# Weight block sums on GpSimd: operations of 512 columns in place of 1024

## The chip, the cores and the metric

The kernel runs on the 8 cores of one Trainium2 chip. Each core computes 2048 of the 16384 positions (2 sequences of 8192), with 512 earlier positions as a halo, and the cores exchange nothing. The metric is device time of the slowest core, in microseconds (us). TensorE multiplies matrices, VectorE and ScalarE do elementwise work, GpSimd does a little of it and issues the weight loads, SyncE issues the transfers of x and of the output.

## The reference

One layer, float32 in and out, D = 1024, inner width of the feed-forward 2816:

```python
x = x + 0.5 * swiglu(rmsnorm(x, ffn1_norm), ffn1_w_gate, ffn1_w_up, ffn1_w_down)
h = rmsnorm(x, mix_norm)
u = h @ w_in                       # 512 pool channels, q, k, v
y_pool = pool_mixer(u[..., :512], pool_w, pool_scale) @ w_branch_pool
y_attn = chunk_attention(q, k, v, rel_bias) @ w_branch_attn
gates = sigmoid(h @ w_gate + b_gate)           # two branches of 1024
x = x + (gates[0] * y_pool + gates[1] * y_attn) @ w_out
x = x + 0.5 * swiglu(rmsnorm(x, ffn2_norm), ffn2_w_gate, ffn2_w_up, ffn2_w_down)
return rmsnorm(x, final_norm)
# swiglu(x, g, u, d) = (silu(x @ g) * (x @ u)) @ d
```

## The kernel before

Activations lie transposed in SBUF, channels on partitions and positions in windows of 512 columns; `xs` holds two windows in float32, `hs` the same two normalised, in bfloat16. Five feed-forward passes and two mixer stages follow one another: pass 0 (halo and second window of the first half, first feed-forward), pass 1 (first window), mixer A, pass 2 (second feed-forward of the first half), pass 3 (first feed-forward of the second half), mixer B, pass 4 (second feed-forward). A pass has an up part (gate and up products, silu, product into `areg`) over 11 weight slots GU of 4096 columns, and a down part over 8 slots DN. A matmul is 128 x 128 weights by 512 columns.

**Paired steps.** In passes 2, 3 and 4 the slots from the third on (9 in each, 27 in all) are not multiplied window by window. `paired` (line 730 on TensorE) computes both windows with seven products of four matmuls for the gate and seven for the up (`w` 0 and 1), 56 matmuls where the plain way has 64, by Strassen's scheme in Winograd's form. For that it needs sums of blocks of the activations, which VectorE forms once a pass (`half_sums`, line 1553, into `th`), and sums of blocks of the weights, which GpSimd forms for each slot (`block_sums`, line 532). A slot has blocks `a[:, j, w, h]` of 512 columns; `j` is the output block, `w` gate or up, `h` the half of the inner dimension. The sums s1, s2 and s4 go to `s` in one of two further slots, and s3 overwrites `a[:, 1, :, 0]`. TensorE takes them in the order m1 m1 m2 m6 m2 m6 m5 m7 m5 m7 m4 m3 m4 m3; m6 reads s2, m5 s1, m7 s3 and m3 s4, first the gate's and then the up's. ScalarE and VectorE take the results out between them.

**Order of the work.** Every engine's program is written out by hand in one order. Engines wait on counts of four semaphores; `GP.did` numbers GpSimd's signals in the order in which they are issued, and `GP.at` gives the number to wait for. `Lean` leaves out a wait for a number that the engine has already waited for on the same semaphore. GpSimd's queue is one order too: `load` (line 523) waits until TensorE has released a ring slot and issues its DMA at 529; in the paired part `stream` (line 548) then forms the sums of the slot loaded one before. At the start of passes 2 and 4 GpSimd first adds the squares of the norm (`sums`, line 561; additions at 568, a cast at 571, a subtraction at 573).

**Neighbours of the sums.** VectorE scales a window into its normalised form with eight operations at line 1451 (`apply`; inputs `xs` and `rtmp`, both in SBUF). In the heads of passes 2, 3 and 4 eight such operations come after the second slot (`after_second`). In pass 2 VectorE also adds, beside its paired work, the squares of a window of the second half (`add_far("G1B0", 20)`, line 1861): five additions at 1477, then a cast at 1481 and a subtraction at 1483, all from SBUF into SBUF. `sum_far("G1B0", 28)` on TensorE (line 1126) waits for that subtraction inside the paired steps, with matmuls at line 635.

Of the kernel before, what the change touches and what calls it, by code (L numbers as in the profile page):

```python
# [10 lines left out]
ALU = mybir.AluOpType  # L11
# [251 lines left out]
def is_summed(k):  # L263
    ph, name = SLOT_LIST[k]
    return ph in PAIRED and name[:2] == "GU" and int(name.split("_")[1]) >= NHEAD
# [43 lines left out]
def build_nc(tables):  # L309
# [11 lines left out]
    with es:  # L321
# [3 lines left out]
        def semaphore(name):  # L325
            return es.enter_context(nc.semaphore(f"s_{name}"))
# [66 lines left out]
        def blocks_of(k):  # L393
            return ring[:, SLOT_AT[k], :].rearrange("p (j w h c) -> p j w h c", j=2, w=2, h=2)

        def summed_of(k):
            return ring[:, SUMS_AT[k], 0:3072].rearrange("p (n w c) -> p n w c", n=3, w=2)
# [24 lines left out]
        def acc_ap(nid):  # L422
            if nid in ("G1A0", "G1B0"):
                return r_ap(0)
            if nid == "G1B1":
                return ftmp[:, 2, :]
            s = half_of(nid)
            if nid[:2] == "G3":
                return areg[:, 16512 + s * 1024:16512 + (s + 1) * 1024].bitcast(F32)
            return ftmp[:, 3 + s, :]  # L430
# [5 lines left out]
        def low_ap(nid):  # L436
            return acc_ap(nid)[:, 0:256].bitcast(BF16)
# [6 lines left out]
        s_mm, s_act, s_dve, s_gps = (semaphore(x) for x in ("matmuls", "act", "dve", "gpsimd"))  # L444
# [14 lines left out]
        GP = Count(s_gps, tables.get("gp"))  # L459
# [59 lines left out]
        def gpsimd_engine(e):  # L519
            q = Lean(e)  # L520
            slots = iter(range(len(SLOT_LIST)))

            def load():
                k = next(slots)
                i = SLOT_AT[k]
                o, size = SLOT_OFF[SLOT_LIST[k][1]]
                if SLOT_FREED_BY[k] >= 0:
                    q.wait_ge(s_mm, MM.at("slot", SLOT_FREED_BY[k]))
                e.dma_start(out=ring[:, i, 0:size], in_=wst[:, o:o + size]).then_inc(s_ring[i], 16)  # L529
                return k  # L530

            def block_sums(k):

                a, s = blocks_of(k), summed_of(k)
                q.wait_ge(s_ring[SLOT_AT[k]], 16 * SLOT_NTH[k])
                q.wait_ge(s_mm, MM.at("slot", SUMS_FREED_BY[k]))
                e.tensor_tensor(out=s[:, 0], in0=a[:, 1, :, 0], in1=a[:, 1, :, 1],  # L537
                                op=ALU.add).then_inc(s_gps, GP.did("s1", k))
                q.wait_ge(s_gps, GP.at("s1", k))
                e.tensor_tensor(out=s[:, 1], in0=s[:, 0], in1=a[:, 0, :, 0],  # L540
                                op=ALU.subtract).then_inc(s_gps, GP.did("s2", k))
                e.tensor_tensor(out=a[:, 1, :, 0], in0=a[:, 0, :, 0], in1=a[:, 1, :, 0],
                                op=ALU.subtract).then_inc(s_gps, GP.did("s3", k))
                q.wait_ge(s_gps, GP.at("s2", k))
                e.tensor_tensor(out=s[:, 2], in0=a[:, 0, :, 1], in1=s[:, 1],
                                op=ALU.subtract).then_inc(s_gps, GP.did("s4", k))

            def stream(last):

                while True:  # L550
                    k = load()
                    if is_summed(k - 1) and is_summed(k - 2):
                        block_sums(k - 1)
                    if is_summed(k) and not is_summed(k - 1):
                        if k == last:
                            return
                        block_sums(k)
                    if k == last:
                        return

            def sums(nid):

                for kc in range(1, 6):
                    i = SQ.of(nid, kc)
                    q.wait_ge(s_act, AC.at("sq", nid, kc))
                    if kc > 1:
                        q.wait_ge(s_gps, GP.at("add", nid, kc - 1))
                    e.tensor_tensor(out=acc_ap(nid), in0=acc_ap(nid), in1=sqt[:, i, :],
                                    op=ALU.add).then_inc(s_gps, GP.did("add", nid, kc))
                q.wait_ge(s_gps, GP.at("add", nid, 5))  # L570
                e.tensor_copy(out=sqt[:, i, :], in_=acc_ap(nid)).then_inc(s_gps, GP.did("high", nid))
                q.wait_ge(s_gps, GP.at("high", nid))
                e.tensor_tensor(out=low_ap(nid), in0=acc_ap(nid), in1=sqt[:, i, :],
                                op=ALU.subtract).then_inc(s_gps, GP.did("low", nid))

            def load_part(k, c, n):

                o = SLOT_OFF[SLOT_LIST[k][1]][0] + 1024 * c
                e.dma_start(out=ring[:, k, 1024 * c:1024 * (c + n)],
                            in_=wst[:, o:o + 1024 * n]).then_inc(s_part[k][c], 16)  # L580

            def load_halo(kp):
                e.dma_start(out=xs[:, 2 * kp:2 * kp + 2, 0:512],
                            in_=xTv[:, 2 * kp:2 * kp + 2, 0:512]).then_inc(s_xh[kp], 16)

            load_halo(0)
            load_part(0, 0, 1)
            for kp in range(1, 4):  # L590
                load_halo(kp)
            for c in range(1, 4):
                load_part(0, c, 1)
            for kp in range(4):
                e.dma_start(out=xs[:, 2 * kp:2 * kp + 2, 512:1024],
                            in_=xTv[:, 2 * kp:2 * kp + 2, 1024:1536]).then_inc(s_xa[kp], 16)
            load_part(1, 0, 1)
            load_part(1, 1, 1)
            load_part(1, 2, 2)
            next(slots)  # L600
            next(slots)
            for w, p in (("A", 2), ("B", 4)):
                stream(SLOT_NO[p, f"GU2_{NHEAD}"])
                for nid in NORM_OUT[w]:
                    sums(nid)
                block_sums(SLOT_NO[p, f"GU2_{NHEAD}"])
            stream(len(SLOT_LIST) - 1)

        def tensor_engine(t):
            q = Lean(t)  # L610
# [7 lines left out]
            def weights(ph, name):  # L618
                k = SLOT_NO[ph, name]
                q.wait_ge(s_ring[SLOT_AT[k]], 16 * SLOT_NTH[k])  # L620
                return k
# [108 lines left out]
            def paired(p, jp, side):  # L730

                k = weights(p, f"GU{PASS_F[p]}_{jp}")
                a, sm = blocks_of(k), summed_of(k)
# [3 lines left out]
                def product(bank, lhs, rhs, start):  # L737
                    for c in range(4):
                        ins = t.matmul(bank_ap(bank), lhs[:, c * 128:(c + 1) * 128], rhs(c),  # L739
                                       start=start and c == 0, stop=c == 3, skip_group_check=True)  # L740
                    return ins
# [18 lines left out]
                def m6(w):  # L760
                    q.wait_ge(s_act, AC.at("t1", p, jp, w))
                    q.wait_ge(s_dve, DV.at("th", p, 1))
                    q.wait_ge(s_gps, GP.at("s2", k))
                    product(w, sm[:, 1, w], lambda c: th[:, 1, c], False).then_inc(s_mm, MM.did("m6", p, jp, w))

                def m5(w):
                    b = next(thirds)
                    by = (DV, ("a", p, j1, 1)) if w else (DV, ("c12", p, jp, 0))
                    emptied(BANK.put(b, ("fifth", p, jp, w), by))
                    q.wait_ge(s_dve, DV.at("th", p, 0))  # L770
                    q.wait_ge(s_gps, GP.at("s1", k))
                    product(b, sm[:, 0, w], lambda c: th[:, 0, c], True).then_inc(s_mm, MM.did("m5", p, jp, w))

                def m7(w):
                    q.wait_ge(s_act, AC.at("t2", p, jp, w))
                    q.wait_ge(s_dve, DV.at("th", p, 3))
                    q.wait_ge(s_gps, GP.at("s3", k))
                    product(w, a[:, 1, w, 0], lambda c: hs[:, c, 512:1024], False).then_inc(s_mm, MM.did("m7", p, jp, w))

                def m4(w):  # L780
# [4 lines left out]
                def m3(w):  # L785
                    b = BANK.of("fifth", p, jp, w)
                    q.wait_ge(s_act, AC.at("t3", p, jp, w))
                    q.wait_ge(s_gps, GP.at("s4", k))
                    product(b, sm[:, 2, w], rows(n1, 4, 1), False).then_inc(s_mm, MM.did("m3", p, jp, w))

                m1(0)
# [1144 lines left out]
```

## Time and profile before

| | us |
|---|---|
| Two runs | 1472.68 and 1499.64, median 1486.16 |
| Profiled execution, own time | 1474.4 |
| Its span (slowest core, 5 of 0 to 7) | 1472.5 |
| Spans of the cores | 1468.4 to 1472.5 |
| TensorE busy | 1436.1 (98%) |
| VectorE busy | 742.0 (50%) |
| ScalarE busy | 544.7 (37%) |
| GpSimd busy | 339.4 (23%) |

The span runs from the first to the last instruction of the slowest core; the profiled execution's own time has 1.9 us more around it. Busy times of different engines overlap. Matmuls are pipelined, so their durations (379 ns) are longer than the distance from one to the next; the granted clock, given as a share of 2.4 GHz, says how fast TensorE was allowed to run. All rows are of core 5 and all stretches count from its first instruction.

### The profile page before, as it was taken

The page shows a single profiled execution, that of the slowest core. Times are in us where ns is not written, and L with a number is a line of the kernel's source. Part 1 is how long each engine was busy: PE and PEld are TensorE (multiplying, and loading weights), DVE is VectorE, ACT ScalarE, POOL GpSimd, SP SyncE. Part 2 cuts the span into 40 slices and gives each one's busy share as a digit, 9 for nine tenths or more (in the row PEclk, how much of TensorE's full clock was granted, in tenths as well). Part 3 has the DMA queues.
Part 4 walks back from the last instruction along what each step waited for, and adds up shares of the span by engine and source line. Part 5 has one row for each costly group of instructions (what it writes and reads, how often), then busy time and mean ns, then how long its engine had stood idle before and what let it go on. Part 6 is the DMA issues. An engine that isn't in the chain of part 4 may idle for free.

```text
span 1472.5 us, 21208 instructions; the slowest of 8 cores (1468.4 to 1472.5 us)
## 1 busy us (share of the span) xinstructions
PE 1436.1 (98%) x7522; PEld 664.0 (45%) x7522; DVE 742.0 (50%) x1130; ACT 544.7 (37%) x845; POOL 339.4 (23%) x277
## 2 busy tenths in 40 slices
PE   8999999999999999997999899999999999999997
PEld 5444444444444444443444344444444444444445
DVE  3435546222437666557545655532637665555425
ACT  4223112211347633454422244411347634344312
POOL 3000000001000004475500267600000005477200
PEclk9999999999999999999999999999999999999999
DMA  9952345998651361443372874454450325344623
GB/s 201 195 120 47 60 88 96 192 176 138 104 94 22 57 116 31 113 87 57 72 163 39 224 161 88 74 108 77 81 95 2 59 41 103 57 87 86 111 48 115
DMA packets 32038, 142.93 MB, mean 97 GB/s; under 512 B 2880, under 2 KB 5312, under 8 KB 21568
## 3 DMA queue, kind: packets, MB, share of 16 engines
q0 software_dynamic: 19728, 119.28, 45.1%
q1 hardware_dynamic: 12208, 22.28, 4.6%
q8 instruction: 64, 1.05, 0.3%
q14 instruction: 38, 0.31, 0.1%
HBM read 248.25 MB, written 8.39 MB: 174 GB/s over the span
## 4 chain that ended last, share of the span: by engine, by line
PE 92%; DVE 4%; issue 2%; ACT 1%; DMA 1%; POOL 0%; DVEq 0%; ACTq 0%; POOLq 0%
PE ps L852 21%; PE ps L739 21%; PE ps L836 19%; PE ps L631 11%; PE ps L954 8%; PE ps L1017 4%; PE ps L1000 2%; PE ps L976 2%; DVE hs L1451 1%; PE ps L635 1%; DMA xs<-xT 1%; PE ps L899 1%; PE ps L713 0%; DVE rtmp L1477 0%; ACT L1168 0%
## 5 line engine op out<-in xcount | busy, mean ns | idle before, releaser
L852 PE MATMUL ps<-areg,ring 128*128 128x512 bf16 x1518 | 330.2, 379 | 0.0
L836 PE MATMUL ps<-hs,ring 128*128 128x512 bf16 x1376 | 302.9, 381 | 8.8 <-DVE areg L1621 6.0
L529 POOL DMA_DIRECT2D ring<-wst x122 | 65.7, 541 | 1019.0 <-PE ps L852 274.0
L852 PEld LDWEIGHTS ps<-areg,ring 128*128 128x128 bf16 x1518 | 148.6, 98 | 178.0
L836 PEld LDWEIGHTS ps<-hs,ring 128*128 128x128 bf16 x1376 | 134.8, 98 | 175.0 <-issue 16.5
L739 PE MATMUL ps<-hs,ring 128*128 128x512 bf16 x864 | 210.9, 381 | 0.1
L739 PE MATMUL ps<-Vt,ring 128*128 128x512 bf16 x648 | 163.8, 382 | 3.8 <-DVE Pt L1579 2.5
L1148 ACT ACTIVATE sqt<-xs 128x512 bf16<-128x512 f32 x89 | 55.9, 629 | 262.1 <-DVE xs L1644 174.2
L739 PEld LDWEIGHTS ps<-hs,ring 128*128 128x128 bf16 x864 | 84.8, 98 | 103.6 <-issue 3.1
L631 PE MATMUL ps<-areg,ring 128*128 128x512 bf16 (+1 forms) x544 | 117.0, 367 | 0.0
L739 PEld LDWEIGHTS ps<-Vt,ring 128*128 128x128 bf16 x648 | 63.7, 99 | 82.7 <-issue 8.2
L1644 DVE SCALAR_TENSOR_TENSOR xs<-ps,xs 128x512 f32<-128x512 f32 x53 | 36.6, 691 | 122.1 <-PE ps L852 122.1
L1219 ACT ACTIVATE ftmp<-ps 128x512 f32<-128x512 f32 x104 | 62.1, 597 | 75.8 <-PE ps L739 75.8
L954 PE MATMUL ps<-hs,ring 128*128 128x512 bf16 x384 | 83.9, 379 | 0.0
L1621 DVE TENSOR_TENSOR areg<-ftmp,ps 128x512 bf16<-128x512 f32 x46 | 31.3, 685 | 103.4 <-PE ps L836 90.5
L631 PEld LDWEIGHTS ps<-areg,ring 128*128 128x128 bf16 x544 | 50.8, 98 | 60.8 <-issue 1.0
L1758 DVE TENSOR_TENSOR ps<-ps,biasT 128x512 f32<-128x512 f32 (+1 forms) x80 | 43.6, 581 | 54.5 <-PE ps L976 54.5
L1261 ACT ACTIVATE ftmp<-ps 128x512 f32<-128x512 f32 x46 | 27.5, 597 | 109.2 <-PE ps L836 109.2
L1261 ACT ACTIVATE ftmp<-ftmp 128x512 f32<-128x512 f32 x44 | 27.6, 629 | 102.1 <-DVE ftmp L1531 102.1
L1017 PE MATMUL ps<-hs,ring 128*64 128x512 bf16 x512 | 64.4, 384 | 0.0
L537 POOL TENSOR_TENSOR ring<-ring 128x1024 bf16<-128x1024 bf16 x27 | 58.5, 2167 | 19.7 <-DMA ring<-wst 19.4
L1451 DVE SCALAR_TENSOR_TENSOR hs<-xs,cvt,rtmp 128x512 bf16<-128x512 f32 x64 | 52.1, 873 | 21.5 <-ACT rtmp L1171 21.5
(139 smaller groups left out, 1640.8 us busy)
## 6 DMA issues: line engine op xcount, KB each, us to landing
ring<-wst POOLq DMA_DIRECT2D x80, 1024.0 KB, 9.7
ring<-wst POOLq DMA_DIRECT2D x40, 704.0 KB, 7.3
xs<-xT SPq DMA_DIRECT2D x3, 2048.0 KB, 19.9
outT<-xs SPq DMA_DIRECT2D x12, 512.0 KB, 7.7
areg<-xT SPq DMA_DIRECT2D x3, 1536.0 KB, 15.5
xs<-xT POOLq DMA_DIRECT2D x8, 512.0 KB, 13.5
outT<-xs SPq DMA_DIRECT2D x8, 256.0 KB, 2.7
ring<-wst POOLq DMA_DIRECT2D x6, 256.0 KB, 14.0
```

The source lines that it names most:

```text
L529: e.dma_start(out=ring[:, i, 0:size], in_=wst[:, o:o + size]).then_inc(s_ring[i], 16)
L537: e.tensor_tensor(out=s[:, 0], in0=a[:, 1, :, 0], in1=a[:, 1, :, 1], op=ALU.add).then_inc(s_gps, GP.did("s1", k))
L631: ins = t.matmul(out, l(kc), r(kc), start=(kc == 0), stop=(kc == n - 1))
L739: ins = t.matmul(bank_ap(bank), lhs[:, c * 128:(c + 1) * 128], rhs(c), start=start and c == 0, stop=c == 3, skip_group_check=True)
L836: ins = t.matmul(bank_ap(b), ring[:, SLOT_AT[k], base + kc * 128:base + (kc + 1) * 128], hs[:, kc, cols], start=(kc == 0), stop=(kc == 7))
L852: ins = t.matmul(bank_ap(b), ring[:, sl, j * 128:(j + 1) * 128], a_ap(j, s), start=(j == 0), stop=(j == NJ - 1))
L954: ins = t.matmul(bank_ap(b), l, r, start=(kc == 0), stop=(kc == 7))
L1017: ins = t.matmul(ps[64 * e:64 * e + 64, b * 512:(b + 1) * 512], ring[:, SLOT_AT[k], w0:w0 + 64], hs[:, kc, s * 512:(s + 1) * 512], start=( ...
L1148: e.activation(out=sqt[:, i, :], in_=src, func=AF.Square).then_inc(s_act, AC.did("sq", nid, kc))
L1219: e.activation(out=wt_ap(i), in_=bank_ap(b), func=AF.Copy).then_inc(s_act, AC.did(n, p, jp, w))
L1261: e.activation(out=ftmp[:, i, :], in_=src, func=AF.Silu).then_inc(s_act, AC.did("silu", p, j, s))
L1451: e.scalar_tensor_tensor(out=dst, in0=src, scalar=cvt[:, gcol:gcol + 1], in1=r_ap(r), op0=ALU.mult, op1=ALU.mult).then_inc(s_dve, DV.did(" ...
```

## The change

Each of the four operations of `block_sums` on 1024 columns (gate and up at once) becomes two operations on 512 columns, the gate's first. The order is s1 gate, s1 up, s2 gate, s2 up, s3, s3, s4, s4. Each half has a count of its own, GpSimd's own waits are for the half that is read, and each product on TensorE waits for the count of its own half. Blocks, values, slots, loads and the order of the products stay.

```diff
-                e.tensor_tensor(out=s[:, 0], in0=a[:, 1, :, 0], in1=a[:, 1, :, 1],
-                                op=ALU.add).then_inc(s_gps, GP.did("s1", k))
-                q.wait_ge(s_gps, GP.at("s1", k))
-                e.tensor_tensor(out=s[:, 1], in0=s[:, 0], in1=a[:, 0, :, 0],
-                                op=ALU.subtract).then_inc(s_gps, GP.did("s2", k))
-                e.tensor_tensor(out=a[:, 1, :, 0], in0=a[:, 0, :, 0], in1=a[:, 1, :, 0],
-                                op=ALU.subtract).then_inc(s_gps, GP.did("s3", k))
-                q.wait_ge(s_gps, GP.at("s2", k))
-                e.tensor_tensor(out=s[:, 2], in0=a[:, 0, :, 1], in1=s[:, 1],
-                                op=ALU.subtract).then_inc(s_gps, GP.did("s4", k))
+                for w in range(2):
+                    e.tensor_tensor(out=s[:, 0, w], in0=a[:, 1, w, 0], in1=a[:, 1, w, 1],
+                                    op=ALU.add).then_inc(s_gps, GP.did("s1", k, w))
+                for w in range(2):
+                    q.wait_ge(s_gps, GP.at("s1", k, w))
+                    e.tensor_tensor(out=s[:, 1, w], in0=s[:, 0, w], in1=a[:, 0, w, 0],
+                                    op=ALU.subtract).then_inc(s_gps, GP.did("s2", k, w))
+                for w in range(2):
+                    q.wait_ge(s_gps, GP.at("s1", k, w))
+                    e.tensor_tensor(out=a[:, 1, w, 0], in0=a[:, 0, w, 0], in1=a[:, 1, w, 0],
+                                    op=ALU.subtract).then_inc(s_gps, GP.did("s3", k, w))
+                for w in range(2):
+                    q.wait_ge(s_gps, GP.at("s2", k, w))
+                    e.tensor_tensor(out=s[:, 2, w], in0=a[:, 0, w, 1], in1=s[:, 1, w],
+                                    op=ALU.subtract).then_inc(s_gps, GP.did("s4", k, w))
...
                 def m6(w):
...
-                    q.wait_ge(s_gps, GP.at("s2", k))
+                    q.wait_ge(s_gps, GP.at("s2", k, w))
...
                 def m5(w):
...
-                    q.wait_ge(s_gps, GP.at("s1", k))
+                    q.wait_ge(s_gps, GP.at("s1", k, w))
...
                 def m7(w):
...
-                    q.wait_ge(s_gps, GP.at("s3", k))
+                    q.wait_ge(s_gps, GP.at("s3", k, w))
...
                 def m3(w):
...
-                    q.wait_ge(s_gps, GP.at("s4", k))
+                    q.wait_ge(s_gps, GP.at("s4", k, w))
```

## Rows read from the trace of the kernel before

**Rows 1.** The page, busy time of each engine, its share and instructions.

```profile
PE 1436.1 (98%) x7522; PEld 664.0 (45%) x7522; DVE 742.0 (50%) x1130; ACT 544.7 (37%) x845; POOL 339.4 (23%) x277
```

**Rows 2.** What TensorE waited for: us in total, times, longest us.

```profile
PE ps L836 <- DVE areg L1621: 6.0, 1, 6.0
PE ps L635 <- DVE rtmp L1483: 5.3, 1, 5.3
...
PE ps L739 <- DVE Pt L1579: 2.5, 1, 2.5
PE ps L836 <- DVE hs L1451: 2.3, 8, 0.3
...
PE ps L739 <- DVE ps L1579: 1.3, 1, 1.3
```

**Rows 3.** GpSimd's groups: busy us, mean ns | idle before, releaser.

```profile
L537 POOL TENSOR_TENSOR ring<-ring 128x1024 bf16<-128x1024 bf16 x27 | 58.5, 2167 | 19.7 <-DMA ring<-wst 19.4
...
L568 POOL TENSOR_TENSOR areg<-areg,sqt 128x512 f32<-128x512 f32 x20 | 25.9, 1294 | 30.0 <-ACT sqt L1148 29.7
L573 POOL TENSOR_TENSOR areg<-areg,sqt 128x512 bf16<-128x512 f32 x4 | 4.6, 1156 | 0.6
```

**Rows 4.** Timeline of GpSimd in pass 3: start, duration, idle before.

```profile
891.72 0.57 POOL L529 DMA_DIRECT2D ring<-wst  x1 [2.92 <-PE ps L739]
...
894.59 2.12 POOL L540 TENSOR_TENSOR ring<-ring 128x1024 bf16<-128x1024 bf16 x1
896.67 2.12 POOL L542 TENSOR_TENSOR ring<-ring 128x1024 bf16<-128x1024 bf16 x1
...
903.81 0.57 POOL L529 DMA_DIRECT2D ring<-wst  x1 [2.93 <-PE ps L739]
```

**Rows 5.** Timeline of VectorE in pass 2's paired steps: the chain of squares.

```profile
666.97 2.32 DVE L1477 TENSOR_TENSOR rtmp<-rtmp,sqt 128x512 f32<-128x512 f32 x1
...
673.81 2.63 DVE L1477 TENSOR_TENSOR rtmp<-rtmp,sqt 128x512 f32<-128x512 f32 x1
...
678.35 0.69 DVE L1477 TENSOR_TENSOR rtmp<-rtmp,sqt 128x512 f32<-128x512 f32 x1
...
680.95 1.95 DVE L1477 TENSOR_TENSOR rtmp<-rtmp,sqt 128x512 f32<-128x512 f32 x1
683.00 2.15 DVE L1481 CAST sqt<-rtmp 128x512 bf16<-128x512 f32 x1
685.26 2.42 DVE L1483 TENSOR_TENSOR rtmp<-rtmp,sqt 128x512 bf16<-128x512 f32 x1
```

**Rows 6.** Timeline of VectorE at the end of pass 2: the same cast.

```profile
816.15 0.43 DVE L1481 CAST sqt<-ftmp 128x512 bf16<-128x512 f32 x1
```

**Rows 7.** Timelines of VectorE and GpSimd in pass 3's head.

```profile
828.51 12.72 DVE L1451 SCALAR_TENSOR_TENSOR xs<-xs,cvt,rtmp 128x512 f32<-128x512 f32 x8 [2.74 <-ACT rtmp L1171]
...
838.50 2.73 DVE L1451 SCALAR_TENSOR_TENSOR xs<-xs,cvt,rtmp 128x512 f32<-128x512 f32 x4
...
832.94 2.57 POOL L542 TENSOR_TENSOR ring<-ring 128x1024 bf16<-128x1024 bf16 x1
835.47 2.56 POOL L545 TENSOR_TENSOR ring<-ring 128x1024 bf16<-128x1024 bf16 x1
```

**Rows 8.** Windows of pass 2: us, busy by engine, PEclk, DMA share, GB/s.

```profile
688.00:691.00 3.00, 3.00 (x8) 1.03 (x7) 0.28 (x1) 0.63 (x1) 1.66 (x1) 0.50 0.00 0
691.00:694.00 3.00, 3.00 (x11) 1.13 (x10) 1.38 (x2) 0.60 (x1) 0.00 (x0) 0.70 0.00 0
...
700.00:703.00 3.00, 3.00 (x8) 1.06 (x7) 1.38 (x2) 1.45 (x4) 0.00 (x0) 0.50 0.00 0
```

**Rows 9.** Timelines of GpSimd and VectorE in pass 2's head.

```profile
590.77 2.13 POOL L537 TENSOR_TENSOR ring<-ring 128x1024 bf16<-128x1024 bf16 x1
...
597.19 2.12 POOL L545 TENSOR_TENSOR ring<-ring 128x1024 bf16<-128x1024 bf16 x1
...
597.20 2.66 DVE L1451 SCALAR_TENSOR_TENSOR hs<-xs,cvt,rtmp 128x512 bf16<-128x512 f32 x1 [2.96 <-ACT rtmp L1171]
```

## The prediction

> **What bounds the kernel now.** I read the page's engine table first: TensorE is busy for 98% of the span [rows 1], so only what makes it stand, or what slows its clock, can move the time. The second view was the list of what TensorE waited for [rows 2]. It names VectorE and ScalarE, and GpSimd nowhere: no product of a paired step ever stood for a weight block sum. The third view, GpSimd's own groups, gives the price of the operations that change [rows 3]: 2.17 us for one of 1024 columns, four to a slot, 27 slots.
>
> The fourth view is GpSimd's timeline over a slot in the middle of pass 3 [rows 4]. Back to back, an operation starts 2.08 us after the one before (896.67 - 894.59), four fill about 8.6 us of the 12.09 us from one load's issue to the next (903.81 - 891.72), and the engine then sits 2.93 us until TensorE releases the slot for the next load. The sums of a slot are ready before TensorE opens that slot. So GpSimd's length is hidden by 2.9 us a slot, and the finer counts give TensorE nothing that it lacks.
>
> The fifth view is the one that matters: VectorE beside GpSimd. VectorE's additions of squares for the first window of the second half (line 1477, both inputs in SBUF) take 0.69 us when GpSimd is idle and up to 2.63 us when it is in a block sum [rows 5]. The cast, 0.43 us elsewhere [rows 6], takes 2.15, and the subtraction at 1483 takes 2.42. Operations with one input in PSUM keep their length. In pass 3's head eight scalings (1451) go the same way: of 12.72 us the first four take 9.99 (828.51 to 838.50) and the last four, with GpSimd done, 2.73 [rows 7], some 0.66 each; GpSimd's own operations between them last 2.57 in place of 2.12. The two engines alternate, one operation each. TensorE pays: 5.3 and 1.3 us behind the first chain and 6.0 us behind the scalings [rows 2]. These are the only places where the size of a GpSimd operation reaches the end time.
>
> **The change, part by part.**
>
> *Price of a half operation.* No row has 512 bf16 columns. Below: half of 2.08, 1.04 us, if nothing is fixed. Above: 1.29 us, the mean of the 512-column f32 additions at 568, some of them held up by VectorE; the 512-column subtraction at 573, with bf16 out, took 1.16 [rows 3]. I take 1.10, between 1.04 and 1.16. Eight make 8.8 us in place of 8.6 with its one gap for a wait (in the new order each self-wait has another half between it and its producer). Ends 8.3 and 10.3. The 2.93 us behind them cover all of that; the cost is nothing. 
>
> *Waits.* TensorE waits for counts 3, 4, 5, 6, 7, 8 of a slot where it waited for three: one more wait ahead of m6(1), m7(1) and m3(1), 81 in all. m6(0) already stands behind a ScalarE and a GpSimd count, and no such row is in the list of waits [rows 2]; 0. GpSimd gains two self-waits per slot, on work a whole half operation back; 0, by the 2.08 us from 540 to 542 against 2.12 us of work. No DMA is added; loads are issued after the same releases, on the same queue, and the 2.93 us stay between.
>
> *Chain of squares in pass 2 (666 to 703 us).* Additional waits of VectorE now: 2.32, 2.63 and 1.95 against 0.69 give 1.63, 1.94 and 1.26; cast 1.72; subtraction 1.73 [rows 5, 6]. An operation that meets a running GpSimd operation waits for its remainder, so at half the length half is left. The 1.94 stands behind TensorE's 1.3 us stall: 1.0 saved. The last three follow each other without a gap, so each now waits about one GpSimd operation; afterwards 0.63 + 0.89 + 0.89 (1.10 less the 0.21 by which a turn overlaps, next part) = 2.4 in place of 4.7: 2.3 saved of the 5.3. Bounds: 0 (the phases fall as badly) and 6.0 (1.3 + 4.7).
> The clock adds to it. It stood at half (0.50, the lower level of 1.2 GHz) in 688 to 691 and at 0.70 in 691 to 694 [rows 8], with TensorE busy again: 3.0 + 1.8 us at half, 2.4 us lost. After the later 2.5 us stall the slice 700 to 703 is at half too, at least 1.5 us lost. A remaining 3.0 us stall is nearest to that one: I take 1.5 in place of 2.4, 0.9 saved; bounds 0 and 2.4. Sum here **4.2 us** (0 to 8.4).
>
> *Eight scalings in pass 3's head.* A turn of both costs one GpSimd operation and 0.45 us (835.47 - 832.94 = 2.53, less 2.08), so 0.21 of a scaling's 0.66 overlap. Before: 12.7. After, all eight are paired: 8 x (1.10 + 0.45) = 12.4. **0.3 us** saved; with 1.04 it is 0.8, with 1.29 it is 1.2 lost. What the halves give in each wait they take back in their number.
> The Trainium skill (SBUF — State Buffer, "Who interferes with whom") says that a VectorE instruction with two SBUF inputs and a GpSimd instruction that reads SBUF take turns at a shared port, each holding it for its whole length. The trace agrees with the turns, not with the whole length: with a full 0.66 us per turn the estimate by that page would be 8 x 1.76 = 14.1 us, while the rows show 0.45.
>
> *Heads of passes 2 and 4.* GpSimd's sums start at 590.77 and only the last of them meets the scalings that start at 597.20; the first scaling takes 2.66 [rows 9], 1.9 too much, and TensorE follows VectorE there (2.3 us in eight short waits [rows 2], half of it in pass 4's head, which repeats the pattern). After: halves start every 1.10 us, the sixth runs at 597.2, two follow: 0.2 + 0.89 + 0.89 = 2.0 again. 0; ends 0.2 saved and 2.0 lost for each of the two.
>
> Sum: 4.2 + 0.3 + 0 = 4.5 us off the profiled execution's own 1474.4 (span 1472.5 and 1.9 around it): **1470 us**. The two runs shown lie at 1472.7 and 1499.6, median 1486.2, so the profiled one stands 12 below that median and beside the lower; I forecast on its footing.
>
> **Rivals.**
>
> *Nothing moves* (chance 0.22): taking turns costs VectorE the same sum in all places, as my own working has it in three of four. For it: the eight scalings. Against: the chain at 666 meets GpSimd with PSUM operations between, where a shorter block is simply a shorter wait. Time 1473 to 1475.
>
> *More turns, more time* (0.12): the half operation costs 1.29 us, and VectorE's runs of eight are held eight times. It decides from 1.14 us per half in pass 3's head (8 x (h + 0.45) > 12.7). At 1.29: 1.2 + 2 x 2.0 lost, the chain gains only some 2: 1474.4 + 3 = 1477 to 1478, slower than before. For it: the mean at 568; against: 1.16 at 573 with nothing in the way.
>
> *GpSimd becomes the bound of the paired steps* (0.03): eight halves and a load's 0.57 us exceed 12.09 from h = 1.44. Price 27 x (8h - 11.5): 35 us at 1.6, 1509. Only the added waits could make it so long.
>
> *The stall goes altogether* (0.10): the clock does not fall after 686, and the gain nears 8.4 + 0.8: 1465.
>
> *The forecast*, 1467 to 1472: 0.53. That the change doesn't do what it says has no place: the operations are plainly cut, and the counts follow.
>
> **How the numbers follow.** A measurement of this kernel tells 2% (29 us) from no change, hardly less. All cases but the third lie within it: faster 0.01, same 0.95, slower 0.04. Low end 1463: all gains at their bounds, with 2 to spare. High end 1487: it takes in the slower rival at 1478 and the shown median of 1486, since the same kernel gave both 1473 and 1500. The likeliest case's own range is 1467 to 1472.
>
> **What would show it.** GpSimd rows of 512 columns near 1.10 us, 216 of them, GpSimd busier by 5 to 10 us. Additions at 1477 in pass 2 of at most 1.7 us, cast and subtraction near 1.3 and 1.6; TensorE's wait on 1483 at 3 us in place of 5.3, the 1.3 us wait gone. TensorE's wait in pass 3's head still 5 to 6 us, with all eight scalings about 1.5 us apart. Idle time of GpSimd ahead of each load near 2.7 us. Wrong would be: a TensorE wait on GpSimd, half operations over 1.2 us, a stall on 1483 as long as now, or a stretch without these meetings whose length changes.

## The result

Over the timed runs the changed kernel took 1504.3 us in the median and 1482.7 at the lowest, beside 1473.1 and 1472.2 for the kernel before: a ratio of 1.0125, 95% interval 1.0064 to 1.0187. The predicted 1470 us (1463 to 1487) was wrong in its direction. Both kernels have executions in which some cores run 20 us or more longer at a lower clock (3 of 10 timed ones before, 6 of 11 after; that the change makes them more frequent is not shown), the wide interval comes from them, and the profiled executions, 1474.4 us before and 1483.8 after, show none, so they are what is compared here. That 1483.8 lies inside 1463 to 1487 is no merit of the forecast: the upper end stood there for a slower half operation and for the median of 1486. The difference to explain is 9.2 us of span (1472.5 to 1481.7).

What TensorE waited for in the changed kernel (us in total, times, longest us; line numbers from 537 on have moved by 1 to 5):

```profile
PE ps L640 <- DVE rtmp L1488: 8.6, 1, 8.6
PE ps L744 <- ACT ring L1224: 6.0, 1, 6.0
PE ps L841 <- DVE areg L1626: 5.9, 1, 5.9
...
PE ps L744 <- DVE Pt L1584: 2.6, 1, 2.6
PE ps L841 <- DVE hs L1456: 2.3, 8, 0.3
```

Against [rows 2], the wait for VectorE's subtraction rose from 5.3 to 8.6 us, a wait of 6.0 us for ScalarE stands where one of 1.3 for VectorE stood, and the other three are within 0.1 us of what they were. GpSimd is still not the one waited for. The cheapest of its four groups of halves (busy us, mean ns), and its timeline at the end of an undisturbed slot of pass 3:

```profile
L546 POOL TENSOR_TENSOR ring<-ring 128x512 bf16<-128x512 bf16 x54 | 61.8, 1161 | 0.0
```

```profile
908.19 2.26 POOL L550 TENSOR_TENSOR ring<-ring 128x512 bf16<-128x512 bf16 x2
913.01 0.57 POOL L529 DMA_DIRECT2D ring<-wst  x1 [2.56 <-PE ps L744]
```

A half takes 1.16 us there, two in a row take 2.26 (the next starts 1.1 us after the one before), and 2.56 us are idle before the next load where there were 2.93 [rows 4]. The steady slots cost nothing. The loss lies elsewhere. VectorE's chain of squares in pass 2, on its timeline:

```profile
667.12 9.07 DVE L1482 TENSOR_TENSOR rtmp<-rtmp,sqt 128x512 f32<-128x512 f32 x1
...
677.31 0.68 DVE L1482 TENSOR_TENSOR rtmp<-rtmp,sqt 128x512 f32<-128x512 f32 x1
...
687.26 9.00 DVE L1482 TENSOR_TENSOR rtmp<-rtmp,sqt 128x512 f32<-128x512 f32 x1
696.37 0.43 DVE L1486 CAST sqt<-rtmp 128x512 bf16<-128x512 f32 x1
696.90 0.69 DVE L1488 TENSOR_TENSOR rtmp<-rtmp,sqt 128x512 bf16<-128x512 f32 x1
```

Two of the additions last 9.07 and 9.00 us, where none of [rows 5] lasted over 2.63. Between them the one at 677.31 has its plain 0.68 us, and the cast and the subtraction behind them have 0.43 and 0.69 where they had 2.15 and 2.42. GpSimd in the same stretch:

```profile
666.15 0.57 POOL L529 DMA_DIRECT2D ring<-wst  x1 [2.55 <-PE ps L744]
666.74 2.27 POOL L538 TENSOR_TENSOR ring<-ring 128x512 bf16<-128x512 bf16 x2
...
673.40 2.25 POOL L550 TENSOR_TENSOR ring<-ring 128x512 bf16<-128x512 bf16 x2
686.23 0.57 POOL L529 DMA_DIRECT2D ring<-wst  x1 [10.58 <-PE ps L744]
...
714.36 0.57 POOL L529 DMA_DIRECT2D ring<-wst  x1 [18.65 <-PE ps L744]
```

The addition of 667.12 arrives within the first half of a train that runs from 666.74 to 675.65, and ends 0.54 us after the last half. The one of 687.26 does the same. VectorE did not wait for one operation of GpSimd, as it had, but for all eight. From the load issued at 666.15 to the one issued at 714.36, two paired steps and the sum inside them, it is 48.2 us; the kernel before has 38.9 (666.00 to 704.87). The 9.3 us between the two are the whole loss. TensorE's waits account for 8.1 of them (8.6 + 6.0 + 2.6 less 5.3 + 1.3 + 2.5), the clock for most of the rest (window, busy us by engine, PEclk, DMA share, GB/s):

```profile
676.00:679.00 3.00, 1.35 (x4) 0.55 (x5) 2.68 (x5) 2.71 (x6) 0.00 (x0) 0.50 0.00 0
679.00:682.00 3.00, 3.00 (x10) 1.06 (x9) 1.29 (x2) 1.10 (x3) 0.00 (x0) 0.60 0.00 0
...
697.00:700.00 3.00, 2.26 (x6) 0.87 (x7) 1.19 (x2) 0.63 (x1) 0.00 (x0) 0.50 0.00 0
...
709.00:712.00 3.00, 3.00 (x8) 1.06 (x7) 0.69 (x1) 1.93 (x3) 0.00 (x0) 0.50 0.00 0
```

Behind the 6.0 us wait there is a stretch near half clock (0.50, 0.60) that the kernel before did not have: behind its 1.3 us wait the granted clock is 1.00. The two later ones answer to its two [rows 8]. In the head of pass 3, by contrast, the two engines took turns as before, and the eight scalings lasted 12.6 us in place of 12.7 [rows 7]:

```profile
838.00 12.60 DVE L1456 SCALAR_TENSOR_TENSOR xs<-xs,cvt,rtmp 128x512 f32<-128x512 f32 x8 [2.74 <-ACT rtmp L1176]
```

So the same halves let VectorE in at one place and kept it out at another. The theories were: **G**, GpSimd hands over only where it has to wait; **K**, the kind of VectorE operation decides; **D**, a load issued just before the train decides; **S**, the shape of the operands decides (2 x 512 columns before, one run of 512 after).

### The profile page after: what moved, and what is told of

It reads as the page before. It is cut to its first block, busy times and chain, and to the rows that moved or that the text cites. A ratio compares the mean times of both kernels' runs of the same rounds, so it can differ in the third digit from the quotient of the medians.

```text
span 1481.7 us, 21451 instructions; the slowest of 8 cores (1477.4 to 1481.7 us)
## 1 busy us (share of the span) xinstructions
PE 1436.3 (97%) x7522; PEld 664.1 (45%) x7522; DVE 749.3 (51%) x1130; ACT 545.6 (37%) x845; POOL 354.8 (24%) x385
## 4 chain that ended last, share of the span: by engine, by line
PE 93%; DVE 3%; issue 2%; ACT 1%; DMA 1%; POOL 0%; DVEq 0%; ACTq 0%; POOLq 0%
PE ps L744 22%; PE ps L857 21%; PE ps L841 20%; PE ps L636 11%; PE ps L959 7%; PE ps L1022 4%; PE ps L1005 2%; PE ps L981 2%; PE ps L640 1%; DVE hs L1456 1%; DMA xs<-xT 1%; PE ps L904 1%; DVE rtmp L1482 1%; PE ps L718 0%; DVE xs L1456 0%
## 5 line engine op out<-in xcount | busy, mean ns | idle before, releaser
L538 POOL TENSOR_TENSOR ring<-ring 128x512 bf16<-128x512 bf16 x54 | 62.1, 1170 | 22.2 <-DMA ring<-wst 21.9
L550 POOL TENSOR_TENSOR ring<-ring 128x512 bf16<-128x512 bf16 x54 | 63.6, 1195 | 0.0
```

What stands on the lines that cost most here:

```text
L538: e.tensor_tensor(out=s[:, 0, w], in0=a[:, 1, w, 0], in1=a[:, 1, w, 1], op=ALU.add).then_inc(s_gps, GP.did("s1", k, w))
L550: e.tensor_tensor(out=s[:, 2, w], in0=a[:, 0, w, 1], in1=s[:, 1, w], op=ALU.subtract).then_inc(s_gps, GP.did("s4", k, w))
```

## Experiments

### The meeting by itself

A kernel of meetings only: GpSimd runs a train, VectorE does one operation beside it. The copy from PSUM to PSUM sets when VectorE arrives.

```diff
+                for n, (train, kind, dma, delay) in enumerate(TESTS):
+                    e.wait_ge(s_go, n + 1)
+                    if dma:
+                        e.dma_start(out=dst[:], in_=wst).then_inc(s_dma, 16)
...
+                    e.tensor_copy(out=ps[:, 0:c], in_=ps[:, 0:c]).then_inc(s_dve, 1)
+                    if kind == "tt":
+                        e.tensor_tensor(out=res[:, 0:512], in0=acc[:], in1=sq[:], op=ALU.add).then_inc(s_dve, 1)
```

> Nothing of the layer is computed: 44 meetings one after the other. In each, GpSimd runs a train of additions (eight of 512 columns in the order and with the waits of the changed kernel; four of 1024 as before; other forms), in some after issuing a 1 MB load, and VectorE, after a PSUM-to-PSUM copy of chosen length, does one operation from SBUF into SBUF. In the changed kernel one VectorE addition lasted 9.07 us beside a train of halves, while scalings in pass 3's head took turns with them (1.64 us each). If the halves themselves keep VectorE out (theory G: GpSimd hands over only where it has to wait between operations), additions beside trains of halves last up to 9 us whether or not a load went before, the train in which each half waits for the one before lets it in after 1.2 to 1.8 us, and four of 1024 give at most 2.7 us. If the kind of VectorE operation decides (theory K), the addition lasts up to 9 us and the scaling at most 1.8 beside the same train. If the load issued just before decides (theory D), only meetings after a load last 9 us. If the shape of the operands decides (theory S), 2 x 256 columns let VectorE in within 1.8 us and one run of 1024 does not within 2.7.

VectorE's timeline. The first three rows are an addition, a scaling and a cast beside eight halves behind a load, the fourth an addition beside four operations of 1024 behind a load, the fifth an addition beside eight halves without a load:

```profile
49.80 9.89 DVE L158 TENSOR_TENSOR res<-acc,sq 128x512 f32<-128x512 f32 x1
...
72.04 9.88 DVE L166 SCALAR_TENSOR_TENSOR res<-acc,oth 128x512 f32<-128x512 f32 x1
...
94.16 9.62 DVE L169 CAST resb<-acc 128x512 bf16<-128x512 f32 x1
...
116.42 3.12 DVE L158 TENSOR_TENSOR res<-acc,sq 128x512 f32<-128x512 f32 x1
...
179.80 1.14 DVE L158 TENSOR_TENSOR res<-acc,sq 128x512 f32<-128x512 f32 x1
```

Theory K fell (9.89, 9.88 and 9.62 us for three kinds), and D got its first support: 9.89 us with the load, 1.14 without it, for the same train. In its plain form G fell with the same 1.14 us, as it wanted up to 9 us with or without a load. But 3.12 us beside operations of 1024 behind a load said that the load alone does not do it. In the forms without waits, and with one ahead of each half, VectorE's operation behind a load was over before the train began, so they could not be told apart here; the next kernel and the second kernel of meetings fill that gap.

### Each half waits for the one before

```diff
+                def before_it(n, w):
+                    q.wait_ge(s_gps, GP.at(n, k, w))
...
+                before_it("s1", 0)
                 e.tensor_tensor(out=s[:, 0, 1], in0=a[:, 1, 1, 0], in1=a[:, 1, 1, 1],
                                 op=ALU.add).then_inc(s_gps, GP.did("s1", k, 1))
```

and likewise ahead of all that follow.

> The changed kernel, with GpSimd waiting before each half for the end of the half before it. Theory G (hand-over only at a wait): the 9 us additions of pass 2 fall to 1.2 to 1.8 us, TensorE's waits of 8.6 and 6.0 us there fall to 3 and 0, and the time is 1468 to 1472, below both kernels. Theories K and D: the additions still last some 9 us and more by the gaps, time 1484 to 1488. GpSimd's train grows by about 0.15 us a half, to some 10 us, still inside the step.

1472.9 us, ratio to the kernel before 0.9998 (0.9988 to 1.0008). TensorE's waits, and VectorE's longest addition of the chain:

```profile
PE ps L846 <- DVE hs L1461: 4.0, 10, 0.9
...
PE ps L645 <- DVE rtmp L1493: 3.0, 1, 3.0
...
675.05 1.66 DVE L1487 TENSOR_TENSOR rtmp<-rtmp,sqt 128x512 f32<-128x512 f32 x1
```

The loss is gone: no addition lasts over 1.7 us, TensorE waits 3.0 us for the subtraction and no longer for ScalarE. The time missed the 1468 to 1472 of G by 1 us and is no better than that of the kernel before. The longer trains meet more of the scalings in the heads of passes 2 and 4 (4.0 us in ten waits, where [rows 2] have 2.3 in eight); whether that is all of it was not taken apart. D in its plain form fell here, as the load still goes ahead of each train.

### The shape, and the kind of VectorE operation

```diff
-                    e.tensor_tensor(out=s[:, 0, w], in0=a[:, 1, w, 0], in1=a[:, 1, w, 1],
+                    h = slice(w * 256, (w + 1) * 256)
+                    e.tensor_tensor(out=s[:, 0, :, h], in0=a[:, 1, :, 0, h], in1=a[:, 1, :, 1, h],
...
-                    q.wait_ge(s_gps, GP.at("s2", k, w))
+                    q.wait_ge(s_gps, GP.at("s2", k, 1))
```

and likewise for the other sums and the other products.

> The changed kernel, with each operation of 512 columns taking 256 of the gate and 256 of the up, so in two runs as the operations of 1024 had, and TensorE waiting for the second of each pair. Theory S (shape): VectorE's additions in pass 2 last at most 1.8 us, and the time is near 1470. Theories G, K and D: they last 9 us as in the changed kernel, 1482 to 1486.

1484.1 us in one run, its first addition on VectorE's timeline:

```profile
665.69 9.09 DVE L1486 TENSOR_TENSOR rtmp<-rtmp,sqt 128x512 f32<-128x512 f32 x1
```

S fell. TensorE waits for the second of each pair in this kernel, and its waits are 8.6 and 6.0 us as with separate counts of gate and up, so those counts are worth nothing that shows.

```diff
-                e.tensor_tensor(out=acc_ap(nid), in0=acc_ap(nid), in1=sqt[:, i, :],
-                                op=ALU.add).then_inc(s_dve, DV.did("add", nid, kc))
+                if nid == "G1B0":
+                    e.scalar_tensor_tensor(out=acc_ap(nid), in0=acc_ap(nid), scalar=1.0, in1=sqt[:, i, :],
+                                           op0=ALU.mult, op1=ALU.add).then_inc(s_dve, DV.did("add", nid, kc))
+                else:
+                    e.tensor_tensor(out=acc_ap(nid), in0=acc_ap(nid), in1=sqt[:, i, :],
+                                    op=ALU.add).then_inc(s_dve, DV.did("add", nid, kc))
```

> The changed kernel, with VectorE's five additions of squares of G1B0 as scalar_tensor_tensor (times 1.0, plus), the kind of the scalings. Theory K (kind): each lasts at most 1.8 us, TensorE's 6.0 us wait goes and its 8.6 us wait falls to about 3, time 1469 to 1473. Theories G, D and S: 9 us as in the changed kernel, 1482 to 1486.

1482.7 us, ratio 1.0068 (1.0047 to 1.0089), and 9.08 us again. K fell a second time:

```profile
667.78 9.08 DVE L1483 SCALAR_TENSOR_TENSOR rtmp<-rtmp,sqt 128x512 f32<-128x512 f32 x1
```

### What shuts VectorE out, and what lets it in

What was left joins G and D. **Theory I**: from the issue of a load until the first moment at which GpSimd has nothing to run, it keeps VectorE out; from then on it hands over after every operation, with or without a wait there. A wait that holds GpSimd up is called a true wait below. In the kernel before, the wait for s1, reached while s1 runs, is that moment. In the changed kernel each wait is for a half that ended one operation earlier, so none ever holds GpSimd up. The rival is **E**: after a load, operations of 1024 hand over by themselves and halves don't.

The second kernel of meetings:

```diff
+                    if train == "free4":
+                        for w in range(4):
+                            op(sums[:, w * 1024:(w + 1) * 1024], ring[:, 0:1024], ring[:, 1024:2048])
+                    elif train == "one":
+                        for w in range(8):
+                            if w == 1:
+                                e.wait_ge(s_gps, n0 + 1)
+                            op(sums[:, w * 512:(w + 1) * 512], ring[:, 0:512], ring[:, 512:1024])
...
```

> Nothing of the layer is computed: 32 meetings as in the first such kernel, now with VectorE arriving once GpSimd's train, behind a 1 MB load, has begun. Theory I: from a load's issue on GpSimd keeps VectorE out until the first moment at which it has nothing to run; from then on it hands over after every operation. Then beside eight halves behind a load VectorE lasts 8 to 10 us; beside four operations of 1024 without any wait as long (8 us and more); with one true wait after the first half at most 1.8 us, at any later arrival too; with a true wait after the fourth half about 4 us; with a tiny operation and a wait ahead of the train at most 1.8 us; with a load from SyncE's queue at most 1.8. Theory E (size after a load): the operations of 1024 let it in after each, wait or not, so at most 2.8 us; halves never, except at a true wait, so with one wait after the first half an arrival at 1.5 us lasts 7 us and more.

VectorE's addition, in this order: beside four operations of 1024 without any wait behind a load; the same without the load; eight halves behind a load with one true wait after the first, met within the first half; the same train, met after it; the same with three additions in a row; a tiny operation and a wait ahead of eight halves; eight halves with a load from SyncE's queue; with a load of 64 columns from GpSimd's; a true wait only after the fourth half:

```profile
59.92 9.34 DVE L194 TENSOR_TENSOR res<-acc,sq 128x512 f32<-128x512 f32 x1
...
82.60 2.11 DVE L194 TENSOR_TENSOR res<-acc,sq 128x512 f32<-128x512 f32 x1
...
163.13 2.15 DVE L194 TENSOR_TENSOR res<-acc,sq 128x512 f32<-128x512 f32 x1
...
175.76 1.11 DVE L194 TENSOR_TENSOR res<-acc,sq 128x512 f32<-128x512 f32 x1
...
186.00 5.27 DVE L197 TENSOR_TENSOR res<-acc,sq 128x512 f32<-128x512 f32 x3
...
210.28 1.33 DVE L194 TENSOR_TENSOR res<-acc,sq 128x512 f32<-128x512 f32 x1
...
276.33 1.14 DVE L194 TENSOR_TENSOR res<-acc,sq 128x512 f32<-128x512 f32 x1
...
297.00 9.89 DVE L194 TENSOR_TENSOR res<-acc,sq 128x512 f32<-128x512 f32 x1
...
393.00 5.46 DVE L194 TENSOR_TENSOR res<-acc,sq 128x512 f32<-128x512 f32 x1
```

E fell with the first row, as operations of 1024 shut VectorE out for 9.34 us when nothing in their train waits, and again with the fourth: behind the true wait halves let it in after 1.11 us. The others are as theory I has them, with two sizes missed: an addition that arrives ahead of the true wait lasts 2.15 us, where at most 1.8 was expected, and the last row 5.46 where about 4 was. Behind the one true wait three additions in a row take 5.27 us together: the later boundaries, at which nothing waits, let VectorE in as well. The last row fits in kind: its only true wait lets VectorE in after four halves (5.46 us, 4.4 more than the 1.1 of a free hand-over). The size of the load does not matter (9.89 us behind 64 columns), nor does traffic as such: a load issued by SyncE at that time leaves 1.14.

One pair of meetings of the same kernel, which no theory had been written for, narrows theory I. There GpSimd issues its load and then waits until it has landed. The addition, the load's issue, and the first halves after the landing:

```profile
340.46 0.68 DVE L194 TENSOR_TENSOR res<-acc,sq 128x512 f32<-128x512 f32 x1
...
339.26 0.58 POOL L116 DMA_DIRECT2D dst<-wst  x1 [1.38 <-ACT ps L91]
...
347.98 2.25 POOL L105 TENSOR_TENSOR sums<-ring 128x512 bf16<-128x512 bf16 x2 [8.14 <-DMA dst<-wst]
```

An addition 1.2 us after the load's issue, with the load still on its way and GpSimd idle, kept its 0.68 us, and so did one that began 0.15 us after an issue, while it still ran. So neither the issue nor the load in flight shuts VectorE out by itself; a train that follows the issue without a break does. An addition that is over by the time the train starts is not held up: in the first meeting of this kernel, eight halves behind a load, it ended as the train began and had 0.68 us.

In the layer itself, first the smallest repair of the changed kernel:

```diff
                 for w in range(2):
+                    if w:
+                        q.wait_ge(s_gps, GP.at("s1", k, 0))
                     e.tensor_tensor(out=s[:, 0, w], in0=a[:, 1, w, 0], in1=a[:, 1, w, 1],
```

> The changed kernel, with one more wait on GpSimd: the up half of s1 waits for the gate half of s1, the only wait of a slot that is not yet fulfilled when it is reached. Theory I: VectorE's additions in pass 2 last at most 1.7 us, TensorE waits 3 us in place of 8.6 and not 6.0, the train stays at some 9.1 us, and the time is 1467 to 1472. Theory E: only the first boundary is open, additions that arrive later in a train last up to 8 us, time 1476 to 1484.

1469.0 us, ratio 0.9975 (0.9965 to 0.9984): a little below the kernel before and some 14 us below the changed one. TensorE's waits, and the longest addition of the chain:

```profile
PE ps L746 <- DVE Pt L1586: 2.6, 1, 2.6
PE ps L642 <- DVE rtmp L1490: 2.4, 1, 2.4
...
670.48 1.61 DVE L1484 TENSOR_TENSOR rtmp<-rtmp,sqt 128x512 f32<-128x512 f32 x1
```

And the reverse, the kernel before with the gap closed:

```diff
+                e.tensor_tensor(out=s[:, 2, 0], in0=a[:, 0, 0, 0], in1=a[:, 0, 0, 1],
+                                op=ALU.add).then_inc(s_gps, GP.did("fill", k))
                 q.wait_ge(s_gps, GP.at("s1", k))
```

> The kernel before (operations of 1024 columns), with an operation of 512 columns between s1 and s2, whose result the last of the slot overwrites; so the wait for s1 is fulfilled when it is reached and the train has no gap. Theory I: VectorE's additions that arrive behind a load last up to 9.5 us, TensorE waits 8 us and more, time 1482 to 1487, though no operation was halved. Theory E: at most 2.8 us each, as before, time 1473 to 1476.

1485.4 us, ratio 1.0087 (1.0073 to 1.0100), though no operation is halved. TensorE's waits, then VectorE's first addition of the chain:

```profile
PE ps L637 <- DVE rtmp L1485: 9.2, 1, 9.2
PE ps L741 <- ACT ring L1221: 6.6, 1, 6.6
...
666.42 9.63 DVE L1479 TENSOR_TENSOR rtmp<-rtmp,sqt 128x512 f32<-128x512 f32 x1
```

The loss of the change can thus be made without the change and taken out of it by one wait.

### What the turns themselves cost

The places that the prediction named were tested by keeping the engines apart. First the chain's price, by asking for its result later:

```diff
-            up(2, sum_far("G1B0", 20 + 8), lambda: sum_rest("G3A1"))
+            up(2, sum_far("G1B0", 20 + 10), lambda: sum_rest("G3A1"))
...
-            up(2, scale_far("G1B0", 20), "G3A1")
+            up(2, scale_far("G1B0", 20, 3), "G3A1")
```

> The kernel before, with TensorE's sum of squares of G1B0 two ticks (half a paired step, some 6 us) later and ScalarE's scale likewise. The turns stay as they are, only who waits for them changes: if TensorE's 5.3 us wait and the half clock behind it are the price of the chain of squares, the wait goes and the time is 1464 to 1469; if the chain only holds up something else, 1471 to 1475.

1468.1 us, ratio 0.9960 (0.9945 to 0.9975). The chain keeps its turns (the subtraction 2.42 us, as in [rows 5]), but TensorE no longer waits for it; the longest wait left there is one of 2.4 us:

```profile
685.47 2.42 DVE L1483 TENSOR_TENSOR rtmp<-rtmp,sqt 128x512 bf16<-128x512 f32 x1
...
PE ps L739 <- DVE ftmp L1579: 2.4, 1, 2.4
```

Then the scalings, in the kernel before:

```diff
                 q.wait_ge(s_mm, MM.at("slot", SUMS_FREED_BY[k]))
+                first = {SLOT_NO[p, f"GU{PASS_F[p]}_{NHEAD}"]: NORM_AFTER[p] for p in PAIRED}
+                if k in first:
+                    q.wait_ge(s_dve, DV.at("h", first[k], 7))
```

> The kernel before, with one more wait on GpSimd: the sums of the first summed slot of passes 2, 3 and 4 start only when VectorE has finished the eight scalings of that head. If the taking of turns is what TensorE waits for in pass 3's head (eight scalings in 12.7 us where 5.3 would do), its 6.0 us wait goes, some 2 us of half clock behind it too, and 1 to 1.9 us in each of the other two heads: time 1461 to 1465. If the wait has another cause (the scale that ScalarE delivers, the order of the products), it stays near 5 us: 1470 to 1474.

1463.4 us, ratio 0.9928 (0.9916 to 0.9941). The eight scalings of pass 3's head:

```profile
824.64 5.39 DVE L1455 SCALAR_TENSOR_TENSOR xs<-xs,cvt,rtmp 128x512 f32<-128x512 f32 x8 [2.74 <-ACT rtmp L1175]
```

5.39 us in place of 12.72 [rows 7], and neither of TensorE's waits of the heads, 6.0 and 2.3 us, is left. The two combinations:

> The changed kernel with the one added wait (up half of s1 after the gate half) and with the sum of squares of G1B0 two ticks later on TensorE and ScalarE. If the 2.4 us wait and the clock behind it are all that is left of the chain's price, 1465 to 1467; if the two repairs mend the same loss and the later one already takes all of it, no better than the kernel before with the later sum alone, 1467 to 1469.

1463.4 us, ratio 0.9926 (0.9912 to 0.9939). It is 5 to 6 us below either part alone (1469.0 and 1468.1); the forecast of 1465 to 1467 was missed by 2 us, as the remaining 2.6 us wait shrank to 0.2 too.

> The changed kernel with all three: the one added wait, the later sum, and the sums of each head behind its scalings. If the losses are separate they add up: some 14 us below the kernel before, 1456 to 1461. If the sums of the heads, put off by some 8 us, are late for the first paired step, TensorE waits on GpSimd there and the time is 1462 to 1470.

1449.9 us, ratio 0.9841 (0.9827 to 0.9854), 24 us below the kernel before and beyond the 14 that were expected. The largest item left to TensorE, two waits in attention of 3.2 us together, is an old one, and the sums put off do hold it up a little, here and in one more wait of 0.8 us:

```profile
PE ps L750 <- POOL ring L544: 0.9, 1, 0.9
```

The stretches at a lower clock go with the waits: the mean granted clock of its cores is 0.998, against 0.991 to 0.994 before. Against the kernel before as timed beside them (1473.8 us), the one wait with the later sum brings 10.4 us and the sums behind the scalings 10.4, together 20.8; the 3 us beyond that were not taken apart.

## Why the prediction was wrong

**The places where VectorE meets GpSimd: right.** The whole change of 9.3 us lies in the chain of squares of pass 2, and the heads did what was forecast. That it is the size of a GpSimd operation that acts there was not right: with the size kept and the gap filled the loss is there too (12.6 us).

**Price of a half, steady slots, waits: right, one number off.** Eight halves take 8.9 us (666.74 to 675.65) against 8.8, one starting 1.1 us after the other as taken, though each lasts 1.16; 2.56 us idle ahead of each load against 2.7, and no TensorE wait on GpSimd. But GpSimd was busier by 15 us (354.8 against 339.4), where 5 to 10 stood. Four whole operations kept it busy for 8.4 us of their 8.6, as the gap for the wait is idle time; eight halves keep it busy for all of their 8.9, and 0.5 us a slot makes 14 in 27 slots.

**Eight scalings: right.** 12.6 us against 12.4, TensorE's wait 5.9; heads of passes 2 and 4 unchanged, 2.3 us of waits in both kernels.

**Chain of squares: the step that failed.** It said that an operation that meets a running GpSimd operation waits for its remainder, "so at half the length half is left", and bounded the part from below at nothing saved. The rows did not carry that. Of the five meetings in [rows 5] each either ended at a wait of GpSimd's or came after one, and I took the turns of the heads, where the train starts out of an idle moment, as the rule for a train that starts right behind a load's issue. That the wait for s1 was what opened the door could have been read as a question: of all its parts the change removes exactly the one wait that held GpSimd up, and I entered that as a gap saved. What one_wait, full_filled and the two kernels of meetings show is that behind a load this wait decides between 1.1 or 2.2 and 9.9 us for a meeting with halves. In place of 4.2 us gained, the stretch lost 9.3.

**The clock** moved as the working had it, in the other direction: a third stretch at 0.50 to 0.60 stands behind the 6.0 us wait, and the forecast of 0.9 us gained there became a loss.

**The rivals.** None was this mechanism. The slower ones had more turns or too long a GpSimd, whose prices both grow with the length of a half; neither came about. The bound from below of an unknown cost should have allowed a loss.

**The original forecast came true for another kernel.** With one wait restored the halves bring 1469.0 us, additions of at most 1.7 us and a wait of 2.4 us for the subtraction: the numbers of the forecast (1470, 1.7 and 3.0) under the condition that the prediction had taken for granted. For the changed kernel itself no part of that agreement counts.

The Trainium skill (SBUF — State Buffer, "Who interferes with whom") has the shared port held by one instruction for its whole length, the other engine blocked until then. For trains out of an idle moment the runs agree that it is one instruction at a time (1.14 us beside halves, 2.11 beside 1024). Behind a load of GpSimd's own they do not: the block lasted for eight instructions, 9.89 us, and the measurement decides. What keeps VectorE out from one instruction to the next is open; the load in flight does not do it alone (0.68 us with GpSimd idle).

## What to carry to other kernels

A wait that an engine makes for itself can be what lets another engine in. Before a train of GpSimd operations is cut finer, reordered or filled up, look at which of its waits are still unfulfilled when they are reached, and whether a load is issued right ahead of it; keep one true wait behind the first operation. Better still, keep VectorE's operations from SBUF into SBUF and GpSimd's trains apart in time, which brought 10 us in the heads alone, and ask for a result that meets such a train later (5 us). With the one wait all three brought 24 us, where halves with the one wait alone brought 4.

## What the runs showed of the hardware

- Behind a load issued from GpSimd's own queue, be it 1 MB or 64 columns, GpSimd shut VectorE's operations from SBUF into SBUF out for the rest of its train: 8.0 to 9.9 us for additions, scalings and casts alike beside eight operations of 512 columns, and for additions beside four of 1024.
- The first true wait within the train ends that: 1.1 us for an arrival after it, 2.15 for one within the half ahead of it, 5.46 us where it came behind the fourth half.
- The load alone does not shut VectorE out: 0.68 us for an addition while the load was on its way and GpSimd idle.
- Without such a load, or with it on SyncE's queue, the engines take turns after every operation, waits or none: 1.14 us beside halves, 2.11 beside 1024. An addition with one input in PSUM, behind a load and running into the first of eight halves, kept its 0.68 us.
